# Modulation rows of the low slices first, first pair's products reordered, gate row late, shared rank product

**Trace summary.** The page is one execution under the profiler, slowest core; times in us unless marked ns, Lnnn a source line. Parts: engine busy times, 40 slices in busy tenths (PEclk is TensorE's granted clock), DMA queues, the critical chain, the costliest instruction groups (busy, mean ns, idle before and its releaser), DMA issues.

```text
span 1966.8 us, 30215 instructions
## 1 busy us (share of the span) xinstructions
PE 1926.9 (98%) x10589; PEld 1775.1 (90%) x10589; DVE 1010.6 (51%) x1873; ACT 886.7 (45%) x1908; POOL 574.2 (29%) x646
## 2 busy tenths in 40 slices
PE   7999999999999999999999998999999999999998
PEld 2899999999999999999999996888888888898886
DVE  3878877684444433544444525666665322333333
ACT  3555667853455455444455225777732011112222
POOL 0236644143333412344333000002830033331122
PEclk9999999999999999999999999999999999999999
DMA  8577878877788778777888868656438666564433
GB/s 325 196 273 274 288 277 320 306 257 243 258 277 276 254 289 280 240 231 265 270 277 280 310 225 324 241 210 252 172 135 270 220 219 211 193 218 149 142 128 128
DMA packets 167327, 476.90 MB, mean 242 GB/s; under 512 B 14546, under 2 KB 53900, under 8 KB 158608
## 3 DMA queue, kind: packets, MB, share of 16 engines
q1 hardware_dynamic: 153360, 424.70, 63.2%
q10 hardware_dynamic: 13824, 50.34, 6.4%
HBM read 310.34 MB, written 155.20 MB: 237 GB/s over the span
## 4 chain that ended last, share of the span: by engine, by line
PE 78%; DMA 3%; POOL 2%; DVE 1%; ACT 1%; issue 1%; SPq 0%; DVEq 0%; ACTq 0%
PE bank L2116 39%; PE bank L2418 10%; PE bank L2370 10%; PE bank L2383 5%; PE bank L2247 3%; PE bank L2214 3%; PE bank L2225 2%; PE bank L2312 2%; PE bank L2236 1%; DMA x_st<-in_x 1%; POOL h_lo L997 1%; DMA qd<-qk_dec 1%; PE bank L2255 1%; PE bank L2297 1%; DMA v_ld<-v_dram 1%; PE bank L2141 1%
## 5 line engine op out<-in xcount | busy, mean ns | idle before, releaser
L2116 PE MATMUL bank<-h_hi,w_op 128*128 128x384 f32 x4032 | 1052.6, 336 | 6.0 <-DVE u L1619 3.0
L2116 PEld LDWEIGHTS bank<-h_hi,w_op 128*128 128x128 f32 x4032 | 729.9, 188 | 9.6 <-issue 9.6
L2116 PE MATMUL bank<-h_lo,w_op 128*128 128x384 f32 x2016 | 673.6, 334 | 0.0
L2116 PEld LDWEIGHTS bank<-h_lo,w_op 128*128 128x128 f32 x2016 | 378.7, 188 | 0.0
L1564 DVE TENSOR_TENSOR w_op<-w_raw,w_op 128x512 fp32r<-128x512 f32 x240 | 185.9, 776 | 110.3 <-ACT w_op L1172 106.7
L1172 ACT ACTIVATE w_op<-w_raw 128x512 fp32r<-128x512 f32 x240 | 150.2, 627 | 164.2 <-PE bank L2116 157.1
L1022 POOL TENSOR_TENSOR decs<-decs,qk_s 128x192 f32<-128x192 f32 x192 | 121.8, 671 | 334.8 <-ACT decs L1246 334.5
L2418 PE MATMUL bank<-in_a,pwa 128*128 128x512 f32 (+1 forms) x960 | 197.3, 368 | 0.0
L2418 PEld LDWEIGHTS bank<-in_a,pwa 128*128 128x128 f32 x960 | 167.3, 189 | 30.0
L2370 PE MATMUL bank<-ow,me_hi 128*128 128x512 f32 x576 | 177.4, 389 | 0.0
L1619 DVE TENSOR_TENSOR outs<-bank,u 128x384 f32<-128x384 f32 x180 | 99.6, 553 | 109.6 <-PE bank L2116 108.4
(11 more groups left out here) (240 smaller groups left out, 2655.4 us busy)
## 6 DMA issues: line engine op xcount, KB each, us to landing
w_op<-wt_dram SPq DMA_DIRECT2D x192, 512.0 KB, 5.5
wt_dram<-w_op ACTq DMA_DIRECT2D x96, 512.0 KB, 4.7
w_raw<-in_w_in SPq DMA_DIRECT2D x48, 768.0 KB, 5.9
w_raw<-in_w_in SPq DMA_DIRECT2D x24, 1024.0 KB, 6.8
qk_dec<-decs SPq DMA_DIRECT2D x48, 384.0 KB, 6.8
mg_dram<-outs SPq DMA_DIRECT2D x24, 768.0 KB, 6.9
swap<-qk_s SPq DMA_DIRECT2D x48, 192.0 KB, 5.8
v_dram<-outs SPq DMA_DIRECT2D x24, 384.0 KB, 4.9
```

What stands on the lines that cost most here:

```text
L2116: ins = pe.matmul(bnk, w_op[slot][:, part, k, :], h[:, j, k, :], start=(first and k == 0 and part == 0 and h is h_hi), stop=(k == HK - 1 a ...
```

**Timings so far.**

| what | value |
|---|---|
| median of 3 runs | 1965.98 us |
| the profiled execution's own time | 1968.57 us |
| its span in the trace | 1966.8 us |
| TensorE busy | 1926.9 us, 98% |
| VectorE, ScalarE, GpSimd busy | 51%, 45%, 29% |
| data moved from 10 to 20, 20 to 30, 30 to 40, 40 to 50 us | 413, 431, 367, 159 GB/s |
| granted TensorE clock from 40 to 50 and 50 to 60 us (share of full speed) | 0.90, 0.93 |
| start of the first product of the projection | 59.68 us |
| VectorE's entry into the loop over windows | 68.71 us |

**Task.**

```python
def _layer(x, cond, s_f0, s_b0, rope, w_ada, b_ada, norm_g, w_in, ...):
    ada = jax.nn.silu(cond) @ w_ada + b_ada
    shift, scale, gate = jnp.split(ada, 3, axis=-1)
    h = _rmsnorm(x, norm_g) * (1 + scale[:, None]) + shift[:, None]
    z = h @ w_in
    ...
    q, k, v, gate_a, r_f, r_b, u, gate_b, mg_a, mg_b = jnp.split(z, idx, axis=-1)
    ...
    g_f = (jax.nn.log_sigmoid((r_f @ w_af + b_af).astype(jnp.float32)) / GATE_NORM)
    ...
    o_f, s_f = _gla_scan(q, k, v, g_f, s_f0)
    ...
    y_a = o @ w_proj_a
    ...
    y_b = four @ w_proj_b
    merged = jax.nn.sigmoid(mg_a) * y_a + jax.nn.sigmoid(mg_b) * y_b
    x = x + gate[:, None] * (merged @ w_out)
    return x, s_f, s_b
```

**Patch.** Memory and loads: the four tiles of modulation weights get places from which they can be read while transposed tokens lie in `h32`, they are loaded in the order 0, 2, 1, 3 with the token tiles between them, and both halves of the gate weights (4 and 5) are loaded in pass 3, at window 18. In the start, modulation runs in two halves (channels 0 to 511 first); the first product of the first window is issued before the second half, and the window's other products run in the order 3, 4, 1, 2, 5, 6. A sum of inputs is done on VectorE that GpSimd did. All 32 terms of the gate row are done on VectorE in windows 19 to 22 of pass 3 (before: 16 terms in windows 19 and 20, and two products of 256 columns on TensorE in the start). The part of the two rank products that is the same in both is computed once, copied by ScalarE and added by VectorE.

```diff
-ADA_WINDOW = 21
+GATE_LOAD = 18
+GATE_TERMS = [(w, j) for w in range(19, 23) for j in range(7)][4:24]
+ADA_WINDOW = 22
+FIRST_ORDER = (0, 3, 4, 1, 2, 5, 6)
+MOD_ORDER = (0, 2, 1, 3)
...
-        X0_ORDER = [(1, k) for k in range(KT)] + [(0, k) for k in range(KT)]
+        X0_ORDER = [(b, HK * half + k) for b, half in ((0, 0), (1, 0), (1, 1), (0, 1)) for k in range(HK)]
...
+            load_modulation_halves(0)
+            sp.dma_start(x_a[:, :, :], io["x"][0:3 * P, :].rearrange("(s p) d -> p s d", p=P)).then_inc(s_xl[0], 16)
+            load_modulation(2)
             for s in range(3, TP):
...
+            load_modulation(1)
             load_raw(0)
+            load_modulation_halves(3)
             load_raw(1)
-            for h in range(2):
-                sp.wait_ge(s_ada, 3 + h)
-                sp.dma_start(wada_h[h][:, :, :], io["w_ada"][4][:, :, 256 * h:256 * h + 256]).then_inc(s_big[2 + h], 16)
...
+            act.wait_ge(s_mod, 2)
+            first_modulated(0, 4)
+            first_high(0, 2)
+            for j in range(4):
                 high_weights(0, j)
...
+            first_modulated(4, 8)
+            first_high(3, 4)
+            for j in range(4, NPROD):
+                high_weights(0, j)
+            act.wait_ge(s_mod, 4)
+            first_modulated(8, 16)
+            first_high(4, 8)
+            for j in (1, 2):
                 high_input(0, j)
...
+            def first_sum(done, out, a, b, op):
+                if done:
+                    dve.wait_ge(s_s, done)
+                dve.tensor_tensor(out, a, b, op).then_inc(s_s, 1)
+
+            adarow_copy(0)
+            first_means(0)
+            first_scaled(0)
+            adarow_copy(1)
+            modulation(0)
+            first_modulated(1, 5)
+            first_means(1)
+            first_scaled(1)
...
+            def rank_sum(p):
+                k = use_number[p, 0, ("rank", 1)]
+                dve.wait_ge(s_g, k + 1)
+                dve.wait_ge(s_rsum, 3 * p + 2)
+                dve.tensor_tensor(soft[:, :], bank[use_bank[k]][:, 0:BW], soft[:, :], ALU.add).then_inc(s_rsum, 1)
...
+            low_input(0, 0)
+            sum_weights(0, 0)
+            sum_weights(0, 1)
+            for j in range(4):
+                low_weights(0, j)
             adarow_copy(2)
+            first_modulated(5, 9)
+            dve.wait_ge(s_ha0, 4)
+            dve.wait_ge(s_hv0, 4)
+            first_sum(0, a21, a21, a11, ALU.subtract)
+            low_input(0, 3)
+            sum_weights(0, 2)
+            for j in range(4, NPROD):
                 low_weights(0, j)
             sum_weights(1, 0)
             sum_weights(1, 1)
...
+            adarow_copy(3)
+            modulation(1)
+            first_modulated(9, 17)
...
+            first_sum(1, s2[:, :, :], a22, a21, ALU.add)
+            low_input(0, 4)
             low_input(0, 1)
+            first_sum(2, s1[:, :, :], s2[:, :, :], a11, ALU.add)
             low_input(0, 2)
...
                         elif n == 0 and j == 2:
-                            low_input(0, 6)
+                            third_sum()
+                        elif n == 0 and j in (3, 4):
+                            low_input(0, j + 2)
...
+                    if arg == 1:
...
+                        ranks(bank[use_bank[other]], ((0, 0),), True).then_inc(s_rsum, 1)
+                        ins = ranks(out, ((3, 0), (6, 1)), True)
+                    else:
+                        pe.wait_ge(s_rsum, 3 * p + 2)
+                        ins = ranks(out, ((4, 1),), False)
...
+            ada_row(0)
+            ada_row(1)
+            ada_columns(0)
+            for e in range(HK):
+                turn_x0(e)
+            ada_row(2)
+            for e in range(HK, KT):
+                turn_x0(e)
+            ada_row(3)
...
+            product(0, 0, 0)
+            ada_columns(1)
+            for e in range(KT, 2 * KT):
+                turn_x0(e)
```

More of the change, by code:

```diff
@@ L128, in build @@
         h_lo = r1("h_lo", [P, NPROD, HK, BW], F32R)
[L129 to L137, removed]
+        wada = [Region(kept + at)(f"wada{n}", [P, KT, 512]) for n, at in enumerate((0, 24576, 43008, 67584))]
+        adarow = [Region(kept + at)(f"adarow{n}", [2, 512]) for n, at in enumerate((16384, 40960, 59392, 83968))]
+        rows = Region(kept + 16384)("rows", [C_ALL, P])
         w_op = [r1(f"w_op{n}", [P, 2, HK, P], F32R) for n in range(RING)]
@@ L163, in build @@
         rg = Region(spare_at)
-        wada_g = rg("wada_g", [P, KT, 512])
-        gate_row = Region(spare_at + 32768)("gate_row", [2, 512])
-        gate_acc = Region(spare_at + 34816)("gate_acc", [P, 2, 512])
+        wada_g = [rg(f"wada_g{n}", [P, KT, 512]) for n in range(2)]
+        gate_acc = rg("gate_acc", [P, 2, 2, 512])
+        gate_row = Region(spare_at + 14336)("gate_row", [2, D])
         r1.at = max(rr.at, rh.at, rg.at)
@@ L306, in build @@
         s_rows = sem("s_rows")
-        s_rowt, s_cols, s_silc = sem("s_rowt"), sem("s_cols"), sem("s_silc")
+        s_cols, s_silc = sem("s_cols"), sem("s_silc")
         s_big = [sem(f"s_big{n}") for n in range(4)]
-        s_ada, s_adar, s_adat, s_mod = sem("s_ada"), sem("s_adar"), sem("s_adat"), sem("s_mod")
-        s_x0 = [sem(f"s_x0{n}") for n in range(2)]
+        s_half = [sem(f"s_half{n}") for n in range(2)]
+        s_ada, s_adar, s_gacc, s_mod = sem("s_ada"), sem("s_adar"), sem("s_gacc"), sem("s_mod")
         s_xt0 = sem("s_xt0")
@@ L465, in window_uses @@
             if w == 0:
-                uses[6] += [("rank", 0), ("rank", 1)]
+                uses[6] += [("rank", 1), ("rank", 0)]
             if GATE_WINDOW <= w < GATE_WINDOW + 16:
@@ L489, in build @@
                         last_in[use_bank[k]] = k
-        rank_uses = {use_number[p, 0, ("rank", b)]: 2 * p + b for p in range(NP) for b in range(2)}
+        rank_uses = {use_number[p, 0, ("rank", b)]: 2 * p + 2 - b for p in range(NP) for b in range(2)}
         X_SQUARES = {(X_WINDOW + s // 2 - 1 + s % 2, (4, 0)[s % 2]): s for s in range(TP)}
@@ L498, in x_set, with turn0_bank, turn0_before, made @@
             return 0 if tile < LT else 1
-        X0_ORDER = [(1, k) for k in range(KT)] + [(0, k) for k in range(KT)]
+        X0_ORDER = [(b, HK * half + k) for b, half in ((0, 0), (1, 0), (1, 1), (0, 1)) for k in range(HK)]
+        def turn0_bank(e):
+            return bank[e % 5 if e < KT else (4, 6, 7)[e % 3]]
+        def turn0_before(e):
+            return e - (5 if e < KT else 3) if e >= KT + 3 or 5 <= e < KT else None
+        def made(m):
+            return FIRST_ORDER.index(m) + 1 if m < NPROD else m + 1
+        def nth_input(p, j):
+            return NPROD * p + (FIRST_ORDER.index(j) if p == 0 else j) + 1
         def before(d, c):
@@ L727, in _ @@
                         load_tokens(p, w, 2 * (w + 1 - X_WINDOW) + 1)
-                    if p + 1 == NP and w == ADA_WINDOW - 3:
+                    if p + 1 == NP and w == GATE_LOAD:
                         for d in range(2):
                             sp.wait_ge(s_qst[d], 32 * HEADS * NP)
-                        sp.dma_start(wada_g[:, :, :], io["w_ada"][5]).then_inc(s_big[1], 16)
+                        for half in range(2):
+                            sp.dma_start(wada_g[half][:, :, :], io["w_ada"][4 + half]).then_inc(s_big[half], 16)
                     if p + 1 == NP and w == ADA_WINDOW + 1:
                         sp.wait_ge(s_gc, use_number[p, ADA_WINDOW, ("ada", 1)] + 1)
-                        sp.dma_start(gate_dram[:, 512:D], gate_row[:, :]).then_inc(s_grst, 16)
+                        sp.dma_start(gate_dram[:, :], gate_row[:, :]).then_inc(s_grst, 16)
+                    load_summed(n + 1, 6)
+                    if p + 1 == NP and w == ADA_WINDOW + 1:
+                        sp.wait_ge(s_grst, 16)
                         sp.dma_start(kk[0][:, 1, :], qk_dec[4, :, 1]).then_inc(s_kl[0], 16)
@@ L1023, in decay @@
                     ins.then_inc(s_mul, 1)
-            pool.wait_ge(s_var, 1)
             pool.wait_ge(s_rs, 1)
[L1027 to L1030, removed]
+            for b in range(2):
+                pool.wait_ge(s_var, b + 1)
+                inverse_root(s_rs, 3 * b, 3)
             for p in range(NP):
@@ L1256, in use @@
                 src = bank[use_bank[k]]
+                if kind == "rank" and arg == 1:
+                    act.wait_ge(s_rsum, 3 * p + 1)
+                    act.activation(soft[:, :], bank[use_bank[use_number[p, w, ("rank", 0)]]][:, 0:BW], ACT.Copy).then_inc(s_rsum, 1)
                 act.wait_ge(s_g, k + 1)
-                if kind == "rank":
-                    act.activation(r_t[:, arg * BW:arg * BW + BW], src[:, 0:BW], ACT.Copy).then_inc(s_gc, 1)
+                if kind == "rank" and arg == 1:
+                    act.wait_ge(s_rsum, 3 * p + 3)
+                    act.activation(r_t[:, BW:PW], soft[:, :], ACT.Copy).then_inc(s_gc, 1)
+                elif kind == "rank":
```

(165 more changed lines are left out.)

113 lines of the change are left out of this document (42 added, 71 removed).

**Estimate beforehand.** The prediction took TensorE, busy for 98% of the span, to bound the kernel. Its terms, -2 (start) - 4.2 (shared rank product) + 0.5 (gate terms), made about -5.7 us: 1960.5 us, range 1954 to 1966.5.

**After the run.** About level: a run takes 0.5% more time than it did.

The changed kernel takes 1975.45 us, the median of 5 runs (1973.79 to 1981.07); the kernel before takes 1965.98 us, the median of 5 beside them. The ratio is 1.005, with a 95% interval of 1.0032 to 1.0068: slower by about 9.5 us. The profiled execution of after took 1974.14 us, with a span of 1972.3 us.

The account below looks back on a forecast made before the run.

Parts of the forecast that it names:

- So the seventh product ends some 2 us sooner: First window, start: loop over the pairs begins about 5 us sooner but carries 3.5 us more; counted as -2 us.
- Early modulation: Start: the low slices' modulation moves from 46.86 to an estimated 26 us, once two weight rows and half the tokens landed.
- The loop begins about 5 us sooner: Start, VectorE: adding up its work from 26 us, the loop over the pairs begins about 5 us sooner than at 68.7.
- The loop carries 3.5 us more, a sum and a low part: First window, VectorE: the loop also carries the third sum and one more low part, 3.5 us.
- The shared rank product: Rank products, TensorE's path: 8 of 40 matmuls of 0.175 us removed, 1.4 us in each of three passes, 4.2 us in all.
- The late gate row: Gate terms double from 16 to 32 of 0.75 us, in windows with VectorE about 40% busy: 0.5 us of loss.
- The rival that was named, a lower clock: Start: waits lower TensorE's clock, about 12 us run at half speed, giving 1968 us; no own chance, slower overall 0.10.

**Why the prediction was wrong.**

**The outcome.** Faster was forecast, 1960.5 us; the kernel became slower by 9.5 us. The main cause is the new order of the start: two small operations that TensorE waits for, the copy of the first product's bank on ScalarE and the copy of the last modulation row on VectorE, stand too far back in their engines' queues. With the first moved forward the kernel took 1970.6 us, with both 1965.0 us, against 1975.5 us for the change and 1966 to 1967 us for the kernel before. With the old start and the other two parts of the change it took 1965.6 us, so no other part carries the loss.

**The step that failed: "So the seventh product ends some 2 us sooner".** It ended 11.2 us later. The sum took VectorE's work in the first window as one chain that TensorE follows. It counted waits of VectorE for ScalarE, but no wait of TensorE for ScalarE, nor of VectorE for TensorE. The product that now runs third adds to the bank of the first, so it needs the copy of that bank. In the old order that product was the fifth, and ScalarE reached the copy in time: it ended at 64.6 us, and TensorE ran the first five products from 59.68 to 70.2 us without a wait. From ScalarE's timeline of the kernel before:

```profile
64.12 0.47 ACT L1196 ACTIVATE p<-bank 128x384 f32<-128x384 f32 x1
```

The new order made the product third and left the copy in the loop over windows. It ran at 68.79 us, 21 us after the first product had ended and 7 us after the low part was there. TensorE waited 9.46 us, VectorE then 6.11 us for TensorE, with the last two low parts of the window behind that wait, and the end of the first window moved to 88.8 us from 77.6. Moving the two small copies forward took 5.2 and 5.6 us off that, to 83.6 and 77.9 us, with no work removed.

What the Trainium skill says bears on it: the page "TensorE: Matmul & The Clock Gate", section "Architectural detail: the array is 16× 32×32, not 1× 128×128", calls the queues of ScalarE and VectorE strict FIFO. The trace agrees: ScalarE was idle for 3.56 us in front of a high part, with the copy behind it, whose source had been complete for 14 us when that idle time began.

**Early modulation: right in kind, put too early by 3 us.** The first tokens were to be modulated at 26 us instead of 46.86, and were at 29.02; the first product came 14.5 us sooner. That was worth nothing by itself, as the last products, not the first, set the end of the window.

**The loop begins about 5 us sooner: wrong.** VectorE did the first operation of the loop over windows at 68.50 us, as before (68.71). Of the 5 us, 3 go back to the later modulation. The estimate let VectorE work through its list with short waits for ScalarE only; in the trace it also waited 3.2 us in all for TensorE, around the second half's tokens, which TensorE turned only after the last modulation row was copied, at 51.41 us, 6.2 us after that row's products. The weight work that stood ahead of the copy could have filled those waits.

**The loop carries 3.5 us more, a sum and a low part: mis-sized.** From its first operation in the loop to the end of the window's last low part VectorE took 4.0 us before and 16.3 us in the changed kernel, 6.1 of them the wait for TensorE. With the first copy moved forward, which took that wait away, it still took 10.1 us, 6.1 more than before, as sums of banks and weight parts stand between the third sum and the last low part. (Of the sum's steps, 5 less 3.5 is also 1.5 us and not 2, and 5.7 us below 1965.98 is 1960.3; neither matters here.)

**The shared rank product: right.** 8 matmuls less in each pass are 1.4 us, 11.2 us of distance between the kernels becoming 9.8 over the first of them. Three passes give 4.2 us.

**The late gate row: mis-sized.** The 16 more terms on VectorE made TensorE wait for nothing that the trace shows, though VectorE was 46% busy there and not 40%. But the row's second half needs its own small product on TensorE, 4 matmuls, 1.9 us, where 0.5 us was put for the whole. Of the 7.07 us removed from the start nothing came back: with the old start and the gate products left out, the first product started 2.4 us sooner, TensorE idled for 4.5 us ahead of it and worked at a lower clock (0.84 and 0.83 for 0.93 and 1.00 in the first and the last of three stretches of 10 us), and the first window ended 1.7 us later.

**The rival that was named, a lower clock, is real but second.** It follows the waits. In the changed kernel the granted clock was 0.67 from 50 to 70 us, 0.81 from 70 to 80 and 0.66 from 80 to 90. Busy time of TensorE, granted clock and DMA in three of these stretches:

```profile
50.00:60.00 10.00, 7.81 (x44) 0.67 0.12 34
70.00:80.00 10.00, 7.87 (x36) 0.81 0.15 58
80.00:90.00 10.00, 7.87 (x32) 0.66 0.61 210
```

The last two products took 6.65 us (82.13 to 88.78), about 2.4 more than in the kernel before, and the three before them 8.3 us instead of 6.2. So some 4.5 of the 11.2 us are clock, an estimate from these distances. The prediction named waits among the first products as what lowers the clock and gave that case 1968 us; it priced the slow matmuls, but not the waits themselves. With both copies moved forward this rival is what is left: the last two products began 1.2 us sooner than in the kernel before (72.18 for 73.34 us) and took 5.76 us instead of 4.27, at a granted clock of 0.83, so the window ended at 77.9 us and not before 77.6.

**What stays open.** The medians put the loss at 9.5 us, the profiled executions at 5.6 us; from the end of the projection to the end of the span the traces of the five kernels take 788.4 to 791.7 us, in no order that follows the change, so the account above is exact to the end of the projection and not beyond. With both copies moved forward TensorE still has waits of 2.3, 2.0 and 3.3 us between the first window's products, the last two for low parts of VectorE; VectorE worked for 27.7 of the 29.2 us from 45.6 to 74.8 us, so its own work is close to the limit there. Whether another order could still gain was not tried, nor was the lower clock tested apart from the waits.

**What to carry to other kernels.**

When products are put in a new order, list for each one everything that it waits for, the copy that frees or saves its bank as well as its operands, and look up where that copy stands in its own engine's queue; a product moved forward needs its releasers moved forward too. An operation of half a microsecond that hands over to another engine goes ahead of filler work that nobody waits for yet. Before small work is removed from an engine's waiting time, ask who ends that wait: if another engine does, nothing is gained, and TensorE may come out of the longer gap at a lower clock.

**What the runs showed of the hardware.**

TensorE worked at two speeds in the start, with no change of the instructions. In the kernel before, the 40 matmuls of 384 columns from 77.61 to 84.55 us came 0.173 us apart at a granted clock of 1.00. In the slow stretches they came 0.32 us apart, as the two from 58.53 to 59.17 us in the kernel with the old start and without the gate products. At one column in a clock, an estimate, 0.32 us is 1.2 GHz and 0.173 us is 2.2 GHz.

The slow stretches came after waits, but the length of the last wait alone does not tell: in the kernel before, the matmuls after a wait of 2.99 us kept the fast pace, and with both copies moved forward those after a wait of 1.96 us were slow from 65.5 us on. Right after a wait the first matmuls sometimes still came at the fast pace (0.17 us from 57.56 to 57.73 us in the kernel with the old start and without the gate products), and the slow pace followed while TensorE was already at work; the sixth product of that kernel began fast at 73.52 us and was slow from 74.98 us on. So a wait can be paid for after the work has begun again.

The Trainium skill, page "TensorE: Matmul & The Clock Gate", section "Part 1: The HAM clock gate (the "warmup" mystery)", gives two levels, 1.2 GHz when idle and 2.4 GHz when busy. The slow distance agrees with the lower level; the fast one is 0.013 us longer than 384 columns at 2.4 GHz (0.16 us).
